# A hybrid trunk kernel on one core: routing the expert heads as a stream of its own beside the mixer

## The chip, the cores and the metric

The kernel runs on one core of one Trainium2 chip. The metric is the device time of one launch in microseconds (us); smaller is better. A core has a matrix engine (TensorE, "PE" in the profile; its weight loads are "PEld"), a vector engine (VectorE, "DVE"), a scalar engine (ScalarE, "ACT"), GpSimd ("POOL"), which here does nothing but issue gathers, and SyncE ("SP"), which issues the weight transfers. Every engine works through its own list of instructions in order; semaphores tie the lists together. All transfers share 16 DMA engines.

## What is computed

A decoder trunk of two layers on one sequence of 256 tokens with 1024 features, in float32. Each layer adds a mixer and then a sparse expert block (PEER) to the stream `h`:

```python
def reference(x, attn_norm, ffn_norm, ...):
    h = x
    for layer in range(DEPTH):
        hn = rmsnorm(h, attn_norm[layer])
        ...
        if layer % 2 == 0:
            mix = pool_attention_mixer(hn, ...)
        else:
            mix = ssd_mixer(hn, ...)
        h = h + mix.astype(h.dtype)
        ffn = peer_ffn(rmsnorm(h, ffn_norm[layer]), ...)
        h = h + ffn.astype(h.dtype)
    return h
```

The expert block, for a block of 128 tokens `xb`: 8 heads, each with a query of two halves; each half is scored against 128 keys; the best 16 of each half are combined into 256 candidates; the best 16 of those name the experts of the head.

```python
s = jnp.einsum('nhie,ike->nhik', q, keys)
top_s, top_i = lax.top_k(s, PEER_TOPK)
cand_s = (top_s[:, :, 0, :, None] + top_s[:, :, 1, None, :]).reshape(...)
best_s, best_pos = lax.top_k(cand_s, PEER_TOPK)
idx = jnp.take_along_axis(cand_i, best_pos, axis=-1)
gate = jax.nn.softmax(best_s, axis=-1)
u = expert_u[idx]
act = jax.nn.gelu(jnp.einsum('nhkd,nd->nhk', u, xb))
coef = (gate * act).astype(xb.dtype)
return jnp.einsum('nhk,nhkd->nd', coef, expert_v[idx])
```

So each token picks 8 x 16 = 128 of 16384 experts, and for each of them a row of `expert_u` and a row of `expert_v` must be fetched.

## The kernel before

**Phases.** The 256 tokens are two blocks of 128 (one token a partition). There are four phases, (layer 0, block 0), (layer 0, block 1), (layer 1, block 0), (layer 1, block 1). Each has a *mixer* (pooling and attention in layer 0, `mixer0`; a state-space mixer in layer 1, `mixer1`), the *queries* of the 8 heads, the *routing* of the heads (top 16, candidates, top 16, expert numbers, gates), and then 128 *expert slots*. A slot is one expert of every token of the block.

**A slot.** POOL issues one indirect DMA (L418) that brings, for each of 128 tokens, a row of 2 x 1024 floats into one of 8 places of `ring`: 1.05 MB. DVE multiplies the first half with `hn` and sums it (`dot`, L1271). For every two slots ACT takes the gelu (L900), DVE multiplies with the gates (L1279), ACT makes two small diagonals (L907), and PE adds the weighted second halves into the banks `acc` (`sum_pair`, L743). Only then are the two places of the ring free for the gathers 8 slots on (semaphores `pairs_summed`). After the last slot DVE adds `acc` to `h` (L1298), tells `acc_read`, and PE may begin the next phase's sums.

**Beside the slots.** While phase p's slots run, each engine also does the side work of phase p+1: after its part of slot n it goes on with the side program (`Side.upto`) up to the tick `pace(p, n)`. The side program of an engine is a generator that yields the tick at which each piece is due. `KNOTS` says which tick is reached at which slot; between knots the pace is linear. The mixer of phase p+1 works on the block of phase p-1, so it needs phase p-1's sum in `h`.

**Where the routing stands.** In the code before, DVE's `routing` is the tail of that one side program: queries and routing of a head take four ticks, the mixer and the first routed head have to be done by slot `KNOWN_BY` = 120, and the other seven heads are routed from there to slot `ROUTED_BY` (28, 20, 20, 44) of the phase whose experts they name. The next mixer starts only after that, because the buffers of the routing (`scores`, `cand`, `onehot`, `top_s` and others) lie in the same `scratch` as the mixer's.

**Weights.** SP streams 2 MB chunks into two places of `wbuf` as PE frees them. One chunk a layer is kept.

**Normalisation.** The mixer's norm (`norm` on DVE) multiplies by the gain row; PE transposes the result into `act` banks, ACT copies it to `hnT`. The gains are loaded four times as 128 x 1024 floats.

## Time and profile before

| | us |
|---|---|
| median of 3 runs | 1772.76 (1769.74 to 1774.85) |
| the profiled execution | 1769.74 |
| its span, first to last instruction | 1767.9 |

| engine | busy us | share of the span |
|---|---|---|
| PE | 1232.3 | 70% |
| DVE | 1193.6 | 68% |
| POOL | 606.5 | 34% |
| ACT | 495.8 | 28% |

The transfers sum to 667 MB, of which the gathers on queue 0 are 540.13 MB and the chunks on queue 1 are 124.50 MB. The profile cuts the span into 40 equal slices and gives for each the busy share of the engines and the GB/s that the DMA engines moved. It also gives the same for any stretch of time, lists each instruction with what ended the wait before it, and sums the waits by who waited for whom. An engine's busy share over the whole span is a mean over stages with different limits; the stretches tell more.

### The profile page before, as it was taken

To read this page: it belongs to the slowest core of one execution; us is meant where nothing else is said; L and a number is where in the kernel's file an instruction comes from. 1 tells how busy PE (TensorE), PEld (TensorE's weight loads), DVE (VectorE), ACT (ScalarE), POOL (GpSimd) and SP (SyncE) were. 2 spreads that over 40 slices of the span, in tenths; PEclk is the share of its full clock that TensorE was granted. 3 is DMA by queue.
4 is the path that set the end of the run, shared out by engine and by line. 5 is a ranking of instruction groups with operands and counts; after the bars stand their busy time and mean duration, and the time that the engine had idled before them with its cause. 6 is when DMAs were issued, how large, how long until landed. Compare 5 with 4: busy or idle time off the path is not lost.

```text
span 1767.9 us, 22280 instructions
## 1 busy us (share of the span) xinstructions
PE 1232.3 (70%) x7384; PEld 597.0 (34%) x7384; DVE 1193.6 (68%) x3381; ACT 495.8 (28%) x1139; POOL 606.5 (34%) x588
## 2 busy tenths in 40 slices
PE   6846687675766788696866559869885766655654
PEld 3533222222333466343233327634431333211111
DVE  2379856655889766767368987667854879945554
ACT  1123212411223344362112334334511213311111
POOL 1032253452422333333333223224333334355442
PEclk9978798897888899797988779979988869778776
DMA  8489799999989899898999679999989979999996
GB/s 339 155 355 361 300 414 421 422 424 417 415 346 364 325 412 424 353 418 353 423 406 387 271 298 401 424 399 374 421 370 422 418 313 398 409 403 422 421 421 270
DMA packets 84069, 666.97 MB, mean 377 GB/s; under 512 B 9376, under 2 KB 9520, under 8 KB 10880
## 3 DMA queue, kind: packets, MB, share of 16 engines
q0 software_dynamic: 74464, 540.13, 75.3%
q1 hardware_dynamic: 9216, 124.50, 17.0%
q8 instruction: 58, 0.95, 0.2%
q10 hardware_dynamic: 288, 1.05, 0.1%
q14 instruction: 43, 0.35, 0.1%
HBM read 664.59 MB, written 1.05 MB: 377 GB/s over the span
## 4 chain that ended last, share of the span: by engine, by line
PE 28%; DMA 28%; DVE 27%; issue 10%; ACT 5%; POOL 1%; POOLq 0%; ACTq 0%; DVEq 0%; SPq 0%; PEldq 0%
DMA ring<-in_experts,idx_now 27%; PE acc L743 14%; DVE ring L1271 9%; PE act_bank L490 4%; PE dve_bank L476 3%; DVE scratch L938 2%; PE act_bank L676 2%; ACT diag L907 2%; DVE scratch L1181 1%; DVE scratch L1182 1%; DVE scratch L1184 1%; DVE scratch L1180 1%; DVE h L1298 1%; ACT scratch L778 1%; DVE scratch L1183 1%
## 5 line engine op out<-in xcount | busy, mean ns | idle before, releaser
L1271 DVE CUSTOM_DVE_ANT_0 ring<-ring,hn 128x1024 f32<-128x1024 f32 x512 | 624.6, 1224 | 356.7 <-DMA ring<-in_experts,idx_now 338.9
L743 PE MATMUL acc<-ring,diag 64*64 64x512 f32 x4096 | 635.7, 748 | 318.9 <-ACT diag L907 309.5
L418 POOL DMA_INDIRECT ring<-in_experts,idx_now x512 | 579.2, 1131 | 787.0 <-PE acc L743 636.5
L743 PEld LDWEIGHTS acc<-ring,diag 64*64 64x64 f32 x4096 | 157.7, 158 | 670.5 <-ACT diag L907 430.1
L900 ACT ACTIVATE acts<-dots 128x2 f32<-128x2 f32 x256 | 52.0, 203 | 887.2 <-DVE dots L1271 877.9
L490 PEld LDWEIGHTS act_bank<-hnT,wbuf 128*128 128x128 f32 x1920 | 235.6, 203 | 80.3 <-issue 63.5
L490 PE MATMUL act_bank<-hnT,wbuf 128*128 128x128 f32 x1920 | 248.7, 290 | 18.9 <-DVEq L295 13.4
L907 ACT ACTIVATE diag<-cst,coefs 128x64 f32<-128x64 f32 x512 | 150.3, 340 | 226.7 <-DVE coefs L1279 174.6
L413 POOL COPY idx_now<-idx 128x8 uint32 x64 | 21.8, 341 | 324.7 <-PE acc L743 258.0
L778 ACT ACT_TABLE_LOAD x82 | 105.2, 1283 | 12.6 <-DMA rowc<-in_rows 8.0
L476 PE MATMUL dve_bank<-wbuf,scratch 128*128 128x512 f32 x192 | 93.2, 621 | 4.0 <-DMA wbuf<-in_weights 2.4
L725 PE MATMUL act_bank<-keysT,scratch 128*128 128x128 f32 x128 | 29.0, 363 | 95.4 <-issue 92.3
L900 ACT ACT_TABLE_LOAD x70 | 89.8, 1283 | 6.4 <-ACT scratch L778 0.7
L1279 DVE TENSOR_TENSOR coefs<-acts,gate 128x2 f32<-128x2 f32 x256 | 41.4, 162 | 60.7 <-ACT acts L900 50.1
L938 DVE TENSOR_TENSOR scratch<-scratch 128x512 f32<-128x512 f32 (+4 forms) x109 | 62.4, 573 | 13.0 <-ACTq L295 8.8
L778 ACT ACTIVATE scratch<-act_bank 128x512 f32<-128x512 f32 (+2 forms) x94 | 47.5, 506 | 65.4 <-PE act_bank L476 25.4
L725 PEld LDWEIGHTS act_bank<-keysT,scratch 128*128 128x128 f32 x128 | 22.0, 244 | 123.6 <-issue 123.6
L676 PE MATMUL act_bank<-wbuf,hnT 128*128 128x512 f32 x128 | 60.1, 602 | 0.0
L476 PEld LDWEIGHTS dve_bank<-wbuf,scratch 128*128 128x128 f32 x192 | 34.9, 196 | 64.2 <-issue 63.3
L1088 DVE SCALAR_TENSOR_TENSOR scratch<-scratch,colc 128x128 f32<-128x128 f32 x192 | 53.1, 345 | 0.0
L1271 DVE DVE_READ_ACCUMULATOR2_ANT dots<- 128x1 f32 x512 | 41.9, 82 | 0.0
L778 ACT ACTIVATE scratch<-scratch 128x512 f32<-128x512 f32 (+3 forms) x76 | 32.3, 425 | 23.8 <-DVEq L295 20.4
(112 smaller groups left out, 847.0 us busy)
## 6 DMA issues: line engine op xcount, KB each, us to landing
wbuf<-in_weights SPq DMA_DIRECT2D x56, 2048.0 KB
ring<-in_experts,idx_now POOLq DMA_INDIRECT x512
kept<-in_weights SPq DMA_DIRECT2D x2, 2048.0 KB, 15.0
gains<-in_gains SPq DMA_DIRECT2D x2, 512.0 KB, 12.5
scratch<-in_bias POOLq DMA_DIRECT2D x1, 1024.0 KB, 7.4
gains<-in_gains ACTq DMA_DIRECT2D x2, 512.0 KB, 10.7
out<-h SPq DMA_DIRECT2D x2, 512.0 KB, 8.1
scratch<-in_bands POOLq DMA_DIRECT2D x1, 768.0 KB, 5.1
```

The lines of the kernel that those rows point to most:

```text
L418: pool.indirect_dma_start(ring[:, s], None, io[f"experts{layer}"], bass.IndirectOffsetOnAxis(idx_now[:, j * RING + s:j * RING + s + 1], 0) ...
L476: ins = pe.matmul(out[:, 0:cols], lhsT[:, k], w[:, k], start=first and k == 0, stop=last and k == KD - 1)
L490: ins = pe.matmul(out[:, n * P:(n + 1) * P], w[:, k, j * P:(j + 1) * P], hnT[:, k], start=k == 0, stop=k == KD - 1)
L676: ins = pe.matmul(out_z, hnT[:, k], w[:, k], start=k == 0, stop=k == KD - 1)
L725: ins = pe.matmul(out[:, i * NK:(i + 1) * NK], qT[:, 2 * hd + i], keysT[:, layer, i], start=True, stop=True)
L743: last[rows] = pe.matmul(acc[rows][half][home:home + HALF_P], diag[part, n % DIAGS], ring[part, n % RING, D + half * CW:D + (half + 1) * C ...
L778: lane(act.activation(out, in_, func, **more), name)
L900: act.activation(acts[:, cols], dots[:, cols], ACT.Gelu).then_inc(sem("gelu_done"), 1)
L907: ins = act.activation(diag[:, (q * GROUP + s) % DIAGS], folded, ACT.Copy, scale=coefs[:, q * GROUP + s:q * GROUP + s + 1])
L938: lane(dve.tensor_tensor(out, in0, in1, op), name)
L1088: done = lane.start(dve.scalar_tensor_tensor(out, tiles[:, j, tap:tap + P], taps[:, t, tap:tap + 1], out, ALU.mult, ALU.add))
L1271: dve.tensor_tensor_reduce(out=ring[:, slot, 0:D], in0=ring[:, slot, 0:D], in1=hn[:, phase % NBLK], scale=1.0, scalar=0.0, op0=ALU.mult, o ...
```

## The change

It does seven things.

1. The routing leaves the side program. DVE and ACT now have two side streams: `beside` (mixer, `prepare`, queries) and `routes`. `routes` has four parts a head (top 16 of two halves; candidates; expert numbers; gates), and `ROUTE_DUE` says at which slot each is due: head k of a phase at 16k - 24, and its later parts 3, 6 and 9 slots on. A slot runs `beside` first and `routes` behind it.
2. The buffers of the routing get memory of their own. ACT may write the scores of a head only when the last phase's same head was taken (`scores_taken`).
3. The pace: the mixer starts at slot 0 of the phase before (14 in the first), is done by slot 92 (`MIXED_BY`), and the queries by slot 112 (`ASKED_BY`). Before the first slots of all, four heads are queried (one before), and one is routed, as before.
4. `add_experts` of phase p is done by DVE after the third dot of phase p+1, not after the last of p. DVE's side work of a phase starts behind it.
5. The gain of the mixer's norm is applied when DVE copies the transposed banks to `hnT`; ACT copies nothing there, and the banks are `dve` banks. Two of the four gain loads fall away.
6. `scratch` shrinks, so buffers of `mixer1` overlap in new ways: `y` lies over `x_rows`, the weighted `xdt` over `conv_in`, `decay` and `xT` (DVE waits for ACT's last two silus, `c_ready`, before it writes there, in block 0 alone).
7. `qk_sq` lies over `probs`.

```diff
-T_Q = 3
-T_TOP = T_Q + 3
-T_PART = 4
-T_FIRST = T_TOP + T_PART
-T_ROUTED = T_TOP + PH * T_PART
+T_Q, T_PART = 3, 4
+T_QUERIES = T_Q + T_PART * PH
...
+EARLY_HEADS = 4
+T_EARLY = T_END0 + T_Q + T_PART * EARLY_HEADS - 1
+QUERIED_BY = 14
+MIXED_BY, ASKED_BY = 92, 112
...
-ROUTED_BY = (28, 20, 20, 44)
-KNOWN_BY = 120
...
+ROUTE_PARTS = 4
+ROUTE_LEAD, ROUTE_STEP = 24, 3
+ROUTE_DUE = []
+for _phase in range(PHASES):
+    for _head in range(PH):
+        for _part in range(ROUTE_PARTS):
+            _due = _phase * SLOTS + _head * TOPK - ROUTE_LEAD + _part * ROUTE_STEP
+            ROUTE_DUE.append(max(_due, _part) if _head else _due)
...
+        def routes_due(phase, n):
+
+            return sum(due <= phase * SLOTS + n for due in ROUTE_DUE) - 1
...
-            def norm_transposes(b):
+            def norm_transposes(b, kind):
                 lane.need("hn_ready")
-                transposes(hn[:, b, 0:4 * P], 4)
-                transposes(hn[:, b, 4 * P:8 * P], 4)
+                transposes(hn[:, b, 0:4 * P], 4, kind)
+                transposes(hn[:, b, 4 * P:8 * P], 4, kind)
+                emptied(kind)
...
+                    if layer or b:
+                        lane.need("scores_taken")
...
-                dve.wait_ge(sem("gain_loaded0"), 16 * (layer + 1))
-                stt(hn[:, b], h[:, b], stat[:, 32:33], gains[:, 0], ALU.mult, ALU.mult)
+                ts(hn[:, b], h[:, b], stat[:, 32:33], None, ALU.mult)
                 lane.tell("hn_ready")
+                yield 2
+                dve.wait_ge(sem("consts_loaded"), 16)
+                for n in range(2):
+                    part = slice(4 * n, 4 * n + 4)
+                    tt(hnT[:, part], banks_in.take().rearrange("p (k t) -> p k t", k=4),
+                       mixer_gain[:, layer, part].unsqueeze(2).to_broadcast([P, 4, P]), name="dve_emptied")
...
                 if b + 1 < NBLK:
-                    tt(y.rearrange(by_head, h=SH), xdt.rearrange(by_head, h=SH),
+                    lane.need("c_ready")
+                    lane.need("c_ready")
+                    tt(xdtw.rearrange(by_head, h=SH), xdt.rearrange(by_head, h=SH),
...
+            def experts(phase, beside, routes):
+                first = phase * STEPS
+                for n in range(SLOTS):
+                    g = first + n // BODY
+                    dot(phase, g, n % BODY)
+                    if n == GROUP and phase:
+                        add_experts(phase - 1)
+                        if phase == PHASES - 1:
+                            lane.tell("out_ready")
+                    if n >= GROUP or not phase:
+                        beside.upto(pace(phase, n))
+                    routes.upto(routes_due(phase, n))
+                    if n % GROUP == GROUP - 1:
+                        coefficients(phase, g, n % BODY // GROUP)
```

The order of the instructions at three places. DVE, where phase (layer 0, block 1) ends and phase (layer 1, block 0) begins, before (`ring,dots<-ring,hn` is a dot, `coefs` the gates, `h<-h,acc` the sum of the experts, MAX to MAX_INDEX and what follows the routing):

```order
L1260 RECIPROCAL stat<-stat 128x1
L942 TENSOR_SCALAR gate<-scratch,stat 128x16
L1279 TENSOR_TENSOR coefs<-acts,gate 128x2
L1298 TENSOR_TENSOR h<-h,acc 64x512 x8
L1271 ISA ring,dots<-ring,hn 128x1024
L1271 ISA dots 128x1
L1180 MAX scratch<-scratch 128x8 x2
L1181 MAX_INDEX scratch<-scratch 128x8 x2
L1182 MATCH_REPLACE scratch<-scratch 128x128 x2
L1183 MAX scratch<-scratch 128x8 x2
```

And now, the same place (the rows on `hn,stat` and `stat` at the end are the mean square and the inverse root of the mixer's norm, which goes on below them):

```order
L966 TENSOR_SCALAR gate<-expd,stat 128x16
L1310 TENSOR_TENSOR coefs<-acts,gate 128x2
L1302 ISA ring,dots<-ring,hn 128x1024
L1302 ISA dots 128x1
L1323 TENSOR_TENSOR h<-h,acc 64x512 x8
L989 ISA hn,stat<-h 128x1024
L989 ISA stat 128x1
L966 TENSOR_SCALAR stat<-stat 128x1 x3
L969 SCALAR_TENSOR_TENSOR stat<-stat 128x1
```

The sum of the experts has moved behind the third dot, and the norm of the next mixer stands right behind it, where a head's top 16 stood.

PE at the start of the side work of (layer 1, block 0), before (`acc<-ring,diag` are the pairs, eight rows a pair; `cst,hn` the transposes of the norm):

```order
L743 MATMUL acc<-ring,diag 64x512 x24
L498 MATMUL act_bank<-cst,hn 128x128 x8
L743 MATMUL acc<-ring,diag 64x512 x8
L476 MATMUL dve_bank<-dtw,hnT 128x32 x8
L743 MATMUL acc<-ring,diag 64x512 x8
L490 MATMUL act_bank<-hnT,kept 128x128 x16
```

And now:

```order
L768 MATMUL acc<-ring,diag 64x512 x72
L525 MATMUL dve_bank<-cst,hn 128x128 x8
L768 MATMUL acc<-ring,diag 64x512 x8
L503 MATMUL dve_bank<-dtw,hnT 128x32 x8
L768 MATMUL acc<-ring,diag 64x512 x8
L517 MATMUL act_bank<-hnT,kept 128x128 x24
```

The transposes now come right behind the last pair of the old phase and ahead of the first pair of the new one; before, they stood some twenty slots into the phase.

DVE in the scan of `mixer1` for (layer 1, block 1), before (`scratch<-dve_bank,scratch 128x128 x4` are the arguments of the decays, the 128x256 rows gather a group's output):

```order
L1120 TENSOR_SCALAR scratch<-dve_bank,scratch 128x128 x4
L1279 TENSOR_TENSOR coefs<-acts,gate 128x2
L1271 ISA ring,dots<-ring,hn 128x1024
L1271 ISA dots 128x1
L938 TENSOR_TENSOR scratch<-dve_bank,scratch 128x256
L938 TENSOR_TENSOR scratch<-scratch 128x256
L938 TENSOR_TENSOR scratch<-scratch,dve_bank 128x256
```

And now:

```order
L1151 TENSOR_SCALAR scratch<-dve_bank,scratch 128x128 x4
L1244 TENSOR_TENSOR cand<-top_s 128x128
L966 TENSOR_SCALAR cand<-top_s 128x8
L1211 MAX best<-cand 128x8
L1212 MAX_INDEX best_pos<-best,cand 128x8
L1213 MATCH_REPLACE cand<-best,cand 128x136
L1214 MAX best<-cand 128x8
L1215 MAX_INDEX best_pos<-best,cand 128x8
L966 TENSOR_SCALAR expd<-best 128x16
L1310 TENSOR_TENSOR coefs<-acts,gate 128x2
```

The candidates of a head now stand inside a step of the scan, between the decays and the gates.

## Rows read from the trace of the kernel before

**Rows 1.** The page: span, GB/s in 40 slices, bytes
```profile
span 1767.9 us, 22280 instructions
...
GB/s 339 155 355 361 300 414 421 422 424 417 415 346 364 325 412 424 353 418 353 423 406 387 271 298 401 424 399 374 421 370 422 418 313 398 409 403 422 421 421 270
DMA packets 84069, 666.97 MB, mean 377 GB/s; under 512 B 9376, under 2 KB 9520, under 8 KB 10880
```

**Rows 2.** Busy time by stretch: engines' us and instructions, PE clock, DMA share, GB/s
```profile
core 0: us, PE busy (x) PEld busy (x) DVE busy (x) ACT busy (x) POOL busy (x), PEclk, DMA share, GB/s
118.00:229.00 111.00, 74.64 (x463) 36.93 (x466) 95.95 (x354) 34.95 (x81) 34.98 (x36) 0.80 0.88 343
484.00:617.00 133.00, 88.10 (x592) 49.62 (x594) 111.38 (x394) 40.57 (x91) 38.32 (x38) 0.81 0.87 345
948.00:1081.00 133.00, 87.47 (x588) 49.38 (x590) 110.94 (x391) 40.72 (x91) 37.96 (x38) 0.80 0.81 316
1405.00:1555.00 150.00, 96.73 (x616) 43.98 (x616) 126.02 (x414) 44.38 (x113) 60.03 (x60) 0.81 0.93 373
1576.00:1735.00 159.00, 91.23 (x512) 20.93 (x512) 84.06 (x160) 25.18 (x97) 78.07 (x71) 0.76 1.01 421
1745.00:1768.00 23.00, 10.46 (x48) 2.22 (x48) 10.74 (x18) 1.81 (x7) 0.00 (x0) 0.52 0.31 129
```

**Rows 3.** Timeline of DVE, dots around one routed head: start, us, instruction
```profile
987.72 1.22 DVE L1271 CUSTOM_DVE_ANT_0 ring<-ring,hn 128x1024 f32<-128x1024 f32 x1
...
995.42 1.22 DVE L1271 CUSTOM_DVE_ANT_0 ring<-ring,hn 128x1024 f32<-128x1024 f32 x1
...
1000.34 1.23 DVE L1271 CUSTOM_DVE_ANT_0 ring<-ring,hn 128x1024 f32<-128x1024 f32 x1 [0.19 <-DVE idx L1240]
...
1002.24 1.22 DVE L1271 CUSTOM_DVE_ANT_0 ring<-ring,hn 128x1024 f32<-128x1024 f32 x1
```

**Rows 4.** Timeline between the phases (0, 1) and (1, 0): sum, gathers, first pair
```profile
967.40 5.71 DVE L1298 TENSOR_TENSOR h<-h,acc 64x512 f32<-64x512 f32 x8 [4.85 <-PE acc L743]
...
969.33 0.93 POOL L418 DMA_INDIRECT ring<-in_experts,idx_now  x1 [0.30 <-issue]
...
981.63 3.49 PE L743 MATMUL acc<-ring,diag 64*64 64x512 f32 x16 [5.80 <-ACT diag L907]
...
986.42 1.46 POOL L418 DMA_INDIRECT ring<-in_experts,idx_now  x1 [0.81 <-POOL idx_now L413]
```

**Rows 5.** Timeline of the norm ahead of the second layer-1 mixer
```profile
1046.71 1.22 DVE L965 CUSTOM_DVE_ANT_0 hn<-h 128x1024 f32<-128x1024 f32 x1
...
1050.28 1.29 DVE L945 SCALAR_TENSOR_TENSOR hn<-h,stat,gains 128x1024 f32<-128x1024 f32 x1
...
1056.17 1.21 PE L498 MATMUL act_bank<-cst,hn 128*128 128x128 f32 x8
```

**Rows 6.** DVE's waits, 617:710, 741:822, 1201:1284, 259:424: us, times, longest
```profile
DVE ring L1271 <- DMA ring<-in_experts,idx_now: 28.3, 16, 3.9
...
DVE ring L1271 <- DMA ring<-in_experts,idx_now: 9.0, 4, 4.6
...
DVE ring L1271 <- DMA ring<-in_experts,idx_now: 2.3, 3, 0.9
...
DVE ring L1271 <- DMA ring<-in_experts,idx_now: 58.5, 38, 5.0
```

**Rows 7.** Two stalls inside the first layer-1 mixer: stretches, then timeline rows
```profile
710.00:741.00 31.00, 16.32 (x92) 8.86 (x92) 22.68 (x42) 8.05 (x17) 9.94 (x9) 0.70 0.83 325
822.00:845.00 23.00, 18.94 (x96) 8.21 (x96) 14.10 (x27) 3.75 (x14) 7.74 (x8) 0.80 0.73 288
...
722.41 2.29 DVE L938 TENSOR_TENSOR scratch<-scratch 128x2048 f32<-128x2048 f32 x1
...
724.09 2.07 PE L626 MATMUL dve_bank<-scratch 128*128 128x128 f32 x8 [14.21 <-ACTq L295]
...
824.49 1.97 PE L498 MATMUL dve_bank<-cst,scratch 128*128 128x128 f32 x8 [9.22 <-DVEq L295]
```

201 lines of the change are left out of this document (99 added, 102 removed).

## The prediction

> **What bounds the kernel now.** I read the transfers first, over the whole span, then by stretch, then the waits. The span is 1767.9 us and 667 MB move in it, with slices near 420 GB/s that are separated by lower ones [rows 1]. In the quiet stretch from 1576 to 1735 us, where nothing stands beside the slots, the rate is 421 GB/s with the DMA engines' share at 1.01, and DVE is busy 84 of 159 us [rows 2]: there the transfers are the limit. A gather is 1.05 MB (128 rows of 8 KB), so a slot costs 1.05/0.421 = 2.49 us at that rate. At 421 GB/s all 667 MB take 1584 us; the other 184 us of the span are rate that was lost. So the question for each stretch is how many GB/s are missing, and a loss is its length x (1 - rate/421).
>
> The four stretches in which the routing of seven heads is packed lose most [rows 2]: 118 to 229 us, 111 x (1 - 343/421) = 20.6; 484 to 617, 133 x (1 - 345/421) = 24.0; 948 to 1081, 133 x (1 - 316/421) = 33.2; 1405 to 1555, 150 x (1 - 373/421) = 17.1. Together 94.9 us. DVE is busy 83 to 86% in them, and that is all it can do: around one head, four dots follow one another at 987.72 and 995.42, 1000.34 and 1002.24 [rows 3], which is 14.52 us for four slots instead of 4 x 2.49 = 9.96, with no wait for a transfer. Four dots at 1.23 are 4.9 of it and two gate products some 0.3 (an estimate), so a head costs DVE 9.3 us. In these stretches DVE is the bound.
>
> What is not in them: the tail, 1745 to 1768 us, loses 23 x (1 - 129/421) = 16 us [rows 2]; two stalls inside each layer-1 mixer lose 31 x (1 - 325/421) = 7.1 and 23 x (1 - 288/421) = 7.3 us in the first [rows 7], and I take the second's for the same; the rest, some 45 us, is mostly the start, before there is a gather. The change leaves all of these in place.
>
> **The change part by part.** *The packed routing goes: -94.9.* Head k is now due at slot 16k - 24 with its parts three slots apart. 9.3 us over 16 slots is 0.58 us a slot; with the dot and half a gate product (1.3) that is 1.9 us against 2.49 of transfer. So where nothing else stands beside the slots (phase 3, and the start of phase 0 from slot 4 on) the transfers should set the pace throughout. I count the four losses as gone and put back what the same work costs where it now stands.
>
> *The phase boundary: +8, +8, +1.* The norm of the mixer and the sum of the experts now stand in one place. From the end of the third dot, DVE does the sum (5.7 us, [rows 4]) and the norm (from 1046.71 to the end of the product at 1050.28 + 1.29, 4.9 us, [rows 5]); PE transposes (1.2, [rows 5]); DVE copies two banks with the gain (two products of 512 columns, at the 0.71 that each of the eight sums took, [rows 4]: 1.4). Only then comes PE's first pair of the new phase; from its start to the next gather's issue took 981.63 to 986.42, 4.8 us [rows 4]. That is 18.0 us without a free place in the ring. Five gathers are still on the way when the third dot ends, 5 x 2.49 = 12.5 us of transfer, so the queue is dry for 5.5 us and until a gather has started again. I take 8, between 4 and the whole 17.1 us that lay between two issues before (969.33 to 986.42, [rows 4]), nearer to the first because before, no dot of the new phase had been done by then. This holds ahead of both layer-1 mixers. Ahead of phase 3 there is no mixer, the chain ends 7.5 us earlier, and the transfers cover it: 1.
>
> *The start: +3, and the norm of (0, 1) at slot 15: +2.* Head 1 is still routed in slots 0 to 3, so the first four slots stay at 3.6 us; eight gathers are on the way then. Three more heads are queried ahead of the first slot, on PE and ACT alone; DVE's gates of head 0 wait for ACT behind them, while the first gather is landing. For the norm PE waits from slot 16 to DVE's slot 18 with pairs queued behind it, which five gathers on the way cover. Both are estimates from the loss that remains if one gather comes late.
>
> *Routing beside the mixers: +14.* This is hidden where DVE otherwise waits for gathers. In layer 0's mixer (259 to 424 us, 56 slots) DVE waited 58.5 us for them, and 56 x 0.58 = 32 us of routing fit in. In the convolution (617 to 710, 24 slots) it waited 28.3, and 14 fit in. In the scan (741 to 822 and 1201 to 1284, 24 slots, 22 now) it waited 9.0 and 2.3 [rows 6], and 22 x 0.58 = 12.8 do not fit: 3.8 and 10.5 us more. If DVE's other waits shrink instead it is 0; if they grow as much, 28.
>
> *The two stalls inside a layer-1 mixer: +10.* At the end of the convolution PE waited 14.21 us for ACT's last silu [rows 7], with pairs queued behind; no part of a head falls on slots 34 to 39, so it stays as it is. But DVE now waits for that silu too, in block 0: PE was released at 724.09, DVE went on at 722.41 [rows 7], so 2 us. At the end of the scan PE waits for `y_ready` (9.22 us, [rows 7]); the expert numbers of head 5 are due at slot 62, right there, and cost DVE 1000.34 - 995.42 - 1.23 = 3.7 us [rows 3], plus the gates three slots on: I take 4 in each layer-1 mixer, between 0 and 9.
>
> *Two gain loads go: -2.5* (2 x 0.52 MB at 421 GB/s). The product with the gain moves from a 1024-column instruction to the two copies, which were ACT's; ACT is busy 28% and no chain of the four stretches ends on it. I cost this at nothing beyond the boundary above. The memory of the routing's own costs no time; it is what lets the mixer begin at slot 0.
>
> The sum: 1767.9 - 94.9 + 17 + 5 + 14 + 10 - 2.5 = 1716.5 us of span. The profiled execution took 1.8 us more than its span and is the fastest of three runs, 3.0 under the median; I forecast **1718 us**, 3.1% under the median.
>
> **A rule against it.** The rate in the quiet stretch is 421 GB/s, and slices of 44 us reach 424 [rows 1, 2]. The Trainium skill ("DMA: Bandwidth & Descriptors", Specifications) gives a core about 358 GB/s of HBM as its limit. By that the mean of 377 over the span would already be above what can be had and the change could bring nothing; the trace disagrees with it, in every slice of 420 and more, and its number decides.
>
> **The rivals.** *The boundary and the mixers give more of it back: 1746.* The boundaries cost 17 each, since the transposes stand ahead of the first pair in PE's list whatever DVE has done (+18), and the stall at the end of the scan doubles its extra (+10). For it: PE's list, and that a stall there already empties the queue. Against it: five gathers are on the way at the boundary, none of which had been used before.
>
> *Less is given back: 1688.* The scan takes the routing in its other waits (-14), the expert numbers hide behind PE's transposes (-8), the boundaries cost 4 (-8). For it: the scan's steps also wait for ACT and PE, and DVE can route in such a wait only if a part happens to stand there. Against it: so little of the second scan was a wait for gathers (2.3 of 83 us, [rows 6]) that the parts can hardly vanish in it.
>
> *Slower: DVE becomes the bound of whole mixers.* Under the mixers lie 4.9 + 5.75 + 5.75 heads (78, 92 and 92 slots), 16.4 x 9.3 = 152 us of DVE. If none of it hid, the span would be 1716.5 - 14 + 152 = 1854; it is slower than before from the point where 47% does not hide; at 60% it is 1796. For it: each part of a head stands ahead of the gate product of its slot, and a late gate holds diagonal, pair and gather. Against it: 87 us of waiting for gathers in the two mixer stretches named above, where only 46 are needed.
>
> *No change: the transfers are the limit in the packed stretches too*, and the rate is low there for a reason of its own; 1770. Against it: DVE did not wait there, and the share of the DMA engines was 0.81 to 0.93 [rows 2]. The rule above would end here.
>
> **How the numbers follow.** The forecast has 0.52, the smaller gain 0.20, the larger 0.14, no change 0.04, slower 0.10. A measurement of this kernel tells about 0.3% from no change, 5 us. So faster is 0.85 (the first three, less 0.01 for a smaller gain that goes on to nothing), the same 0.05, slower 0.10. The range takes in the forecast and both neighbours with their bounds: 1684 to 1756.
>
> **What would show it.** If the steps are right, the stretches after each boundary run at 400 GB/s and more from some 25 us on, phase 3 runs at 420 throughout with 2.49 us a slot, and the first gather is issued no later than before. Between the seventh and the ninth gather of a phase ahead of a layer-1 mixer there is a hole of about 18 us in POOL's issues, with some 8 us of dry queue. DVE's waits for gathers fall in the layer-0 mixer and the convolution and all but vanish in the scan. The prediction would be wrong if the rate fell under 400 GB/s over a whole convolution (DVE is the bound after all), if DVE waited for `scores_ready` or `best_exp` between slots, or if a hole at a boundary were 25 us long.

## The result

The changed kernel takes 1746.2 us (median of four; 1744.9 to 1754.8) against 1771.3 us for the kernel before (median of four, three of them the runs given above). The ratio is 0.989, 95% interval 0.986 to 0.992; the two medians stand at 0.986. The forecast was 1718 us. So the change gains 25 us by the medians and some 20 by the ratio, where 55 were forecast: right in sign and inside the range, but less than half of the size.

The page of the changed kernel, span and GB/s in 40 slices, to set against [rows 1]:

```profile
span 1744.9 us, 22273 instructions
...
GB/s 329 161 337 386 384 422 397 397 421 364 422 420 240 423 422 324 403 329 425 396 414 421 311 396 423 371 380 354 387 421 389 422 387 423 421 421 421 416 421 262
```

The long troughs of before are gone and shorter ones stand in other places. I cut the span at the dots of certain slots, and give for each stretch the busy time of the engines, PE's granted clock, the DMA engines' share and the rate (the columns are those of [rows 2]). A loss is again length x (1 - rate/421).

```profile
165.90:187.40 21.50, 17.70 (x86) 6.63 (x87) 11.97 (x26) 3.64 (x14) 5.84 (x7) 0.77 0.67 266
374.20:429.60 55.40, 37.80 (x256) 23.85 (x260) 34.56 (x102) 13.14 (x35) 18.51 (x16) 0.78 0.92 374
510.50:542.30 31.80, 19.70 (x92) 10.69 (x93) 22.05 (x54) 7.47 (x17) 6.41 (x8) 0.52 0.64 253
542.30:575.10 32.80, 31.36 (x266) 23.50 (x264) 27.49 (x99) 13.25 (x25) 10.16 (x11) 1.00 0.91 342
641.80:703.40 61.60, 48.49 (x244) 23.41 (x245) 49.27 (x127) 27.03 (x47) 19.60 (x18) 0.81 0.88 352
703.40:761.90 58.50, 44.40 (x246) 20.81 (x244) 50.47 (x139) 32.00 (x49) 20.10 (x18) 0.92 1.00 408
761.90:783.30 21.40, 18.27 (x92) 6.97 (x96) 13.38 (x29) 3.75 (x14) 8.28 (x9) 0.82 0.60 234
837.80:891.80 54.00, 40.12 (x280) 24.61 (x284) 34.60 (x101) 13.30 (x37) 16.82 (x16) 0.84 0.96 394
967.60:1027.20 59.60, 45.95 (x356) 31.38 (x356) 49.31 (x148) 20.65 (x42) 16.91 (x18) 0.86 0.82 321
1095.40:1213.96 118.56, 90.28 (x488) 43.06 (x488) 103.97 (x278) 56.81 (x92) 40.58 (x36) 0.88 0.96 384
1214.00:1235.10 21.10, 17.58 (x92) 6.81 (x96) 13.31 (x29) 3.75 (x14) 8.17 (x9) 0.85 0.61 230
1289.50:1342.40 52.90, 39.26 (x276) 23.96 (x276) 34.43 (x101) 12.96 (x35) 17.16 (x16) 0.87 0.97 395
1408.80:1430.60 21.80, 13.86 (x80) 3.68 (x80) 16.12 (x33) 3.75 (x14) 7.67 (x9) 0.63 0.90 357
1430.60:1712.60 282.00, 161.25 (x884) 39.63 (x888) 195.42 (x539) 60.94 (x186) 131.28 (x127) 0.72 1.01 420
```

Read the last line first: in the fourth phase 282 us run at 420 GB/s with routing beside every slot, where 150 us ran at 373 before [rows 2]. The transfers set the pace there, as the first step said. The Trainium skill ("HBM Reference", Specifications (TRN2)) says that a core that streams alone measures about 425 GB/s; the 420 here agree with that sentence, and not with the rule of the Trainium skill that the prediction weighed.

The prediction counted 94.9 us as gone and put some back. This is what it put back, place by place, beside what the table shows:

| place | forecast, us | measured, us |
|---|---|---|
| start of the first phase | 3 | 0.9 (103 to 166 us, at 415 GB/s) |
| norm of block 1, layer 0 (slots 16 to 24 of the first phase) | 2 | 7.9 |
| inside the layer-0 mixer | 0 | 4.1 (259 to 321 us, at 393 GB/s) |
| opening of the queries, three phases | 0 | 6.2 + 3.5 + 3.3 = 13.0 |
| boundaries (slots 0 to 16) | 8 + 8 + 1 = 17 | 12.7 + 6.2 = 18.9; 14.2; 3.3; together 36.4 |
| layer-1 mixers from slot 32 to 72, with the stalls that were there before | 2 x 14.4 + 14 + 10 = 52.8 | 10.1 + 1.8 + 9.5 and 10.4 + 9.6: 41.4 |
| sum | 74.8 | 103.7 |

The difference, 28.9 us, is the whole of what the span missed (1744.9 - 1716.5 = 28.4). So the first term, -94.9, holds, and what failed are the terms put back: the boundaries by 19, the queries' opening by 13, the norm at slot 15 by 6, the layer-0 mixer by 4; the layer-1 mixers were priced 11 too high.

**One boundary, read row by row.** Timeline of the changed kernel between the first phase and the second; the first column is the start, the second the duration, in brackets the wait before and what ended it:

```profile
517.03 0.94 POOL L445 DMA_INDIRECT ring<-in_experts,idx_now  x1 [0.30 <-issue]
...
533.25 0.96 POOL L445 DMA_INDIRECT ring<-in_experts,idx_now  x1 [0.81 <-POOL idx_now L440]
...
539.98 1.57 POOL L445 DMA_INDIRECT ring<-in_experts,idx_now  x1 [4.53 <-PE acc L768]
...
548.33 0.94 POOL L445 DMA_INDIRECT ring<-in_experts,idx_now  x1 [5.53 <-PE acc L768]
...
525.43 1.97 PE L525 MATMUL dve_bank<-cst,hn 128*128 128x128 f32 x8 [10.51 <-DVEq L311]
528.26 3.69 PE L768 MATMUL acc<-ring,diag 64*64 64x512 f32 x16 [0.86 <-DVE hnT L962]
531.89 3.62 PE L503 MATMUL dve_bank<-dtw,hnT 128*128 128x32 f32 x16
535.44 3.69 PE L768 MATMUL acc<-ring,diag 64*64 64x512 f32 x16
539.06 6.54 PE L517 MATMUL act_bank<-hnT,kept 128*128 128x128 f32 x48
545.52 1.95 PE L768 MATMUL acc<-ring,diag 64*64 64x512 f32 x16
```

The forecast chain is there to the microsecond: the third dot ends at 515.14, the next gather is issued at 533.25, 18.1 us later (forecast 18.0). Two things the forecast did not have follow. First, the cover is smaller: five gathers had not landed when that dot ended, but by the bytes of the gather queue only 3.9 MB of them were still to move, less than four gathers, 9.3 us at 421 GB/s and not 12.5. The queue moves nothing from 525.9 to 534.9 us, and the first gather behind the hole lands 12.6 us after the last ahead of it (538.89 and 526.29), not 2.5. Second, the queue does not recover at once. Two gathers are 5.0 us of transfer, but they are now issued at 533.25, 539.98 and 548.33, because PE has `dtw` (3.62 us) and then 48 matmuls of the first convolution chunk (6.54) between its pairs. From 510 to 541 us it also has only the lower of its two clock levels (1.2 GHz; 0.52 granted over 510.5 to 542.3), already for the pair ahead of its 10.51 us of waiting: a pair takes 3.69 instead of 1.95.

**Why the first two boundaries differ.** They have the same instructions and holes of the same length (16.2 us between two issues), but lose 18.9 and 14.2. The granted clock parts them. Slots 0 to 8 of the third phase in the changed kernel, then of the second and the third phase in a run that leaves the boundary as it is (the queries' opening without its waits, below):

```profile
967.60:997.40 29.80, 17.30 (x117) 10.58 (x118) 22.11 (x54) 7.47 (x17) 6.27 (x8) 0.71 0.67 268
...
513.80:544.10 30.30, 17.81 (x117) 10.64 (x117) 22.04 (x54) 7.47 (x17) 6.27 (x8) 0.72 0.66 259
...
965.80:997.60 31.80, 19.66 (x92) 10.66 (x93) 22.05 (x54) 7.47 (x17) 6.41 (x8) 0.52 0.62 251
```

In that run it is the third phase that has 0.52 there, and it loses 18.7 in slots 0 to 16; the second, at 0.72, loses 14.9. With the runs of the copies, of the queries over 30 slots and without routing there are ten such boundaries: four at 0.52 to 0.59 lose 18.4 to 18.9, six at 0.70 to 0.73 lose 13.3 to 14.9. In the changed kernel the higher level comes 25.8 us behind the third dot in the second phase and 15.9 in the third, after PE had waited 10.5 and 10.9 us for the norm in each. So some 4 us of a boundary go with the clock, and a difference of that size at one boundary between two runs is to be read beside the granted clock.

### The profile page after: what moved, and what is told of

It reads as the page before. It is cut to its first block, busy times and chain, and to the rows that moved or that the text cites. A ratio compares the mean times of both kernels' runs of the same rounds, so it can differ in the third digit from the quotient of the medians.

```text
span 1744.9 us, 22273 instructions
## 1 busy us (share of the span) xinstructions
PE 1236.7 (71%) x7384; PEld 598.7 (34%) x7384; DVE 1195.2 (68%) x3389; ACT 484.6 (28%) x1123; POOL 605.8 (35%) x588
## 4 chain that ended last, share of the span: by engine, by line
PE 32%; DMA 31%; DVE 22%; issue 8%; ACT 5%; POOL 2%; POOLq 0%; DVEq 0%; ACTq 0%; SPq 0%; PEldq 0%
DMA ring<-in_experts,idx_now 30%; PE acc L768 15%; PE act_bank L517 9%; DVE ring L1302 7%; PE dve_bank L503 3%; DVE scratch L962 2%; ACT diag L929 1%; POOL ring L445 1%; PE act_bank L702 1%; DVE scratch L1117 1%; DVE h L1323 1%; ACT L803 1%; ACT scratch L803 1%; PE act_bank L750 1%; DVE onehot L962 1%
## 5 line engine op out<-in xcount | busy, mean ns | idle before, releaser
L768 PE MATMUL acc<-ring,diag 64*64 64x512 f32 x4096 | 646.8, 763 | 343.0 <-ACT diag L929 327.5
L768 PEld LDWEIGHTS acc<-ring,diag 64*64 64x64 f32 x4096 | 162.3, 161 | 735.8 <-ACT diag L929 475.0
L517 PE MATMUL act_bank<-hnT,wbuf 128*128 128x128 f32 x1920 | 243.9, 287 | 22.8 <-ACT hnT L803 15.6
L517 PEld LDWEIGHTS act_bank<-hnT,wbuf 128*128 128x128 f32 x1920 | 231.7, 200 | 61.4 <-issue 61.1
L1310 DVE TENSOR_TENSOR coefs<-acts,gate 128x2 f32<-128x2 f32 x256 | 41.4, 162 | 82.0 <-ACT acts L922 72.2
L750 PE MATMUL act_bank<-keysT,scratch 128*128 128x128 f32 x128 | 23.3, 308 | 38.0 <-issue 29.8
L962 DVE TENSOR_TENSOR scratch<-scratch 128x512 f32<-128x512 f32 (+3 forms) x45 | 34.8, 773 | 11.3 <-ACTq L311 8.6
L525 PE MATMUL dve_bank<-cst,hn 128*128 128x128 f32 x32 | 7.8, 426 | 41.3 <-DVEq L311 41.3
L750 PEld LDWEIGHTS act_bank<-keysT,scratch 128*128 128x128 f32 x128 | 17.7, 200 | 49.5 <-issue 49.5
## 6 DMA issues: line engine op xcount, KB each, us to landing
gains<-in_gains SPq DMA_DIRECT2D x1, 512.0 KB, 12.4
```

Of the source, the lines that this page charges most:

```text
L517: ins = pe.matmul(out[:, n * P:(n + 1) * P], w[:, k, j * P:(j + 1) * P], hnT[:, k], start=k == 0, stop=k == KD - 1)
L750: ins = pe.matmul(out[:, i * NK:(i + 1) * NK], qT[:, 2 * hd + i], keysT[:, layer, i], start=True, stop=True)
L768: last[rows] = pe.matmul(acc[rows][half][home:home + HALF_P], diag[part, n % DIAGS], ring[part, n % RING, D + half * CW:D + (half + 1) * C ...
L962: lane(dve.tensor_tensor(out, in0, in1, op), name)
```

## The experiments

My theory after this reading: the boundary costs its hole (longer than forecast) and a recovery that PE's side work slows; the queries' opening costs hand-overs between PE, ACT and DVE. The rivals: it is DVE's work itself, wherever it stands; or the routing beside the mixers costs far more than the forecast's 14 us. All ratios are against the kernel before, run beside each (medians 1768 to 1772); the changed kernel's is 0.989 (0.986 to 0.992). Most executions of one kernel lie within some 5 us of their median, so smaller differences between the times of two runs say nothing, and each table is of one execution.

### The mixer six slots later

```diff
-    _from = QUERIED_BY if _phase == 1 else 0
+    _from = QUERIED_BY if _phase == 1 else 6
```

> Edit: ahead of both layer-1 mixers the mixer begins at slot 6 of the phase before instead of slot 0; everything else as changed. The changed kernel lost 18.9 us of transfer in the 16 slots behind the first of these boundaries and 14.1 behind the second. Theory A, the side work on PE stands ahead of the pairs (the norm's transposes ahead of the first pair, three ticks of the first convolution chunk between the next ones), so the sum and the norm become one hole of 16 us in the gathers: with the mixer at slot 6 the first pair follows the sum alone (5.7 + 4.8 = 10.5 us, under the 12.5 that five gathers cover), and the norm's chain (4.9 + 1.2 + 1.4 + 4.8 = 12.3 us) comes when the ring is full again: some 4 us lost at each boundary in place of 18.9 and 14.1, so 1746 - 25 = 1721, a little more if the mixer, in 86 slots instead of 92, loses elsewhere. Theory B, the loss is the work itself on DVE (sum, norm and three dots in a row, which has to be done wherever it stands): the two boundaries lose as much, spread over slots 0 to 24, and the time stays within 6 us of 1746.

Measured: 1734.9 us, ratio 0.981 (0.978 to 0.983), 11 us under the changed kernel where theory A had 25 and B at most 6. Slots 0 to 8 and 8 to 24 of the second and the third phase:

```profile
514.80:536.70 21.90, 11.99 (x65) 3.25 (x66) 19.91 (x47) 3.16 (x12) 7.78 (x9) 0.63 0.82 328
536.70:596.80 60.10, 52.81 (x383) 39.07 (x384) 44.57 (x146) 27.29 (x48) 18.56 (x17) 0.86 0.92 357
967.70:988.70 21.00, 10.55 (x64) 2.96 (x64) 19.39 (x46) 3.17 (x12) 7.43 (x8) 0.75 0.81 327
988.70:1045.10 56.40, 49.57 (x395) 36.72 (x396) 44.51 (x144) 27.29 (x48) 20.59 (x19) 0.94 0.96 381
```

Losses are 4.8 + 9.1 and 4.7 + 5.4 instead of 18.9 and 14.2. With the first pair right behind the sum, the sum costs 4.8; the norm and the opening of the convolution still cost 5 to 9 a few slots later. Half of A is right.

### A slower opening

```diff
     KNOTS.append((_slot + _from, START[_phase]))
+    if _phase > 1:
+        KNOTS.append((_slot + 2, START[_phase] + 2.5))
+        KNOTS.append((_slot + 12, START[_phase] + 7))
```

> Edit: ahead of the layer-1 mixers the opening is as in the changed kernel up to the copies of the transposed norm at slot 2, but from there to slot 12 the mixer goes on at 0.45 ticks a slot instead of 1.17, so that PE has about one row of the first convolution chunk between two pairs instead of three; the later chunks are given more of each slot instead. The changed kernel predicted 8 us of loss at each boundary (the hole in the gathers, less what is on the way) and showed 18.9 and 14.1. Theory A1, the hole itself costs the predicted 8 and the rest is the slow recovery behind it, PE's convolution products held between pairs: the first 16 slots lose 8 to 10 instead of 18.9 and 14.1, the time falls by 10 to 15 us, less what the denser later chunks lose. Theory A2, the hole alone costs it all: the first 16 slots still lose 17 and 13 and the time stays at 1746 or rises, since the convolution is denser later.

Measured: 1744.6 us, 0.986 (0.983 to 0.989). Slots 0 to 8 lose 11.7 and 11.6, slots 8 to 16 lose 2.7 and 2.3 (the changed kernel: 6.2 and 3.2), but slots 16 to 24, where the convolution is now denser, lose 4.7 and 5.0 that were nothing before. The recovery was moved, not saved, and the hole with what is left of the recovery takes 14, more than the forecast 8.

### Open, then pause

```diff
+    if _phase > 1:
+        KNOTS.append((_slot + 2, START[_phase] + 2.5))
+        KNOTS.append((_slot + 24, START[_phase] + 2.6))
...
```

> Edit: ahead of phases 2 and 3 the mixer opens as in the changed kernel (sum, norm, transposes and copies in slots 0 to 2) and then stands still until slot 24; the rest of it is squeezed into slots 24 to 92, so only the loss in slots 0 to 24 is looked at, not the time. It separates the hole in the gathers (16 us between two issues) from the recovery behind it. By the prediction's step (5 gathers on the way: 8 us) 0 to 24 lose 8; by the dry time that the trace of the changed kernel shows (first landing after the hole 10.5 us late, four on the way) 10 to 12, and the remaining 3 to 8 of the changed kernel's 14 to 19 are PE's convolution products between the pairs; if the hole alone makes all, 14 to 19 still.

Slots 0 to 8 and 8 to 24 of the second phase, then 0 to 8 of the third:

```profile
512.20:540.90 28.70, 15.36 (x88) 5.11 (x88) 21.18 (x50) 3.75 (x14) 7.13 (x9) 0.60 0.62 249
540.90:582.50 41.60, 21.28 (x116) 5.28 (x120) 29.18 (x84) 9.10 (x27) 18.55 (x20) 0.67 1.01 419
971.40:1000.80 29.40, 14.46 (x88) 4.85 (x88) 21.81 (x50) 3.75 (x14) 7.78 (x9) 0.71 0.64 255
```

This separates the two: the hole costs 28.7 x (1 - 249/421) = 11.7 and 11.6, and with nothing beside the slots behind it the rate is 419 at once (423 in the third phase), at a granted clock of 0.67 (0.78). POOL's issues behind the hole follow every 1.2 to 1.7 us (issues at 535.04, 536.70, 537.94 and on), not every 7. So of the 18.9 and 14.2 us, 11.7 and 11.6 are the hole and 7.2 and 2.6 the recovery under PE's side work, the longer one at the lower clock. (The whole took 1759.9 us; the squeezed mixer lost elsewhere.)

### The sum left out

```diff
-                for odd in range(2):
+                for odd in range(2) if phase == PHASES - 1 else ():
...
```

> Left out: VectorE's adding of the experts' sums to the stream at the starts of phases 1 to 3 (5.7 us each); the waits around it stay, and the later data differ. If a boundary costs its chain less what is on the way (18 us, 10 covered, 2.4 until a gather lands again), 5.7 us less of chain is 5.7 us less of loss at each of the two boundaries with a mixer, and about 3 ahead of phase 3: slots 0 to 16 lose 9 to 12 instead of 14 to 19, 1746 - 14 = 1732. If the loss is DVE's or PE's work in the opening slots and not the hole, nothing much changes: 1742 and up.

Measured: 1731.4 us, 0.979 (0.976 to 0.981), 14.8 less. Slots 0 to 8 and 8 to 16 of the second phase, 0 to 16 of the third, 0 to 8 of the fourth:

```profile
516.10:542.50 26.40, 19.59 (x95) 10.68 (x96) 16.68 (x47) 7.47 (x17) 7.41 (x8) 0.61 0.77 306
542.50:575.00 32.50, 31.12 (x264) 23.25 (x262) 27.45 (x98) 13.19 (x25) 10.13 (x11) 1.00 0.91 346
967.80:1022.70 54.90, 47.12 (x356) 31.73 (x356) 44.02 (x142) 20.74 (x42) 17.79 (x18) 0.85 0.90 349
1404.10:1423.60 19.50, 10.62 (x68) 2.68 (x69) 11.09 (x26) 3.75 (x14) 8.59 (x9) 0.82 1.01 421
```

Slots 0 to 8 lose 7.2 instead of 12.7, the recovery behind them 5.8 for 6.2, the third phase 9.4 instead of 14.2, the fourth nothing instead of 3.3. What is taken off the chain comes off the hole one for one (5.7 of work, 5.5 and 4.8 of loss): the rest of the chain, 12.4 us, alone uses up the cover of 9.3. Ahead of the fourth phase the same 5.7 us of sum cost 3.3, because there alone the cover takes part of it.

### The sum at the end again

```diff
-                    if n == GROUP and phase:
-                        add_experts(phase - 1)
...
+                add_experts(phase)
...
```

> Edit: the sum of the experts goes back behind the last dot of its phase, where it stood before; the mixer still begins with the next phase. Theory A (a boundary costs what the chain from the last free place to the next first pair takes, less about four gathers on the way, which the trace of the changed kernel showed, not five): the sum now waits for the last pair (gate, diagonal, pair: 4 to 5 us) with DVE idle, then 5.7 us, three dots 3.7 and then the norm: at the two boundaries with a mixer the chain grows by about 5, ahead of phase 3 from 3 to some 12 us lost; together 18 us more, 1764. Rival B, the sum behind two dots only moved the same work: 1746 within 4.

Measured: 1758.7 us, 0.994 (0.992 to 0.996): 12.5 more than the changed kernel, where 18 were expected. Slots 0 to 16 lose 19.8 and 18.3, the first slots of the fourth phase 15.0 x (1 - 201/421) = 7.8. Against the table of the changed kernel, beginning the sum behind the third dot is worth 0.9, 4.1 and 4.5 us at the three boundaries. The 0.9 compares unlike clocks: slots 0 to 8 have 0.68 granted here and 0.52 there. Against the same boundary at 0.71 and 0.72 (14.7 and 14.9 us in the runs of the copies and of the queries' opening) it is 5, and the three together are 13.6, where the times differ by 12.5.

### The queries' opening without its waits

```diff
-                norm_transposes(b, "act")
+                lane.need("hn_ready")
+                transposes(hn[:, b, 0:4 * P], 4, "act")
+                transposes(hn[:, b, 4 * P:8 * P], 4, "act")
+                yield base + 2
+                emptied("act")
...
```

> Edit: only the opening of the queries is changed, in all phases: PE waits for ScalarE's copies of the transposed norm one tick later than it transposes; VectorE does the mean square one tick after the product with the gain instead of right behind it; ScalarE issues its load of the second layer's gains in the middle of the queries instead of at their opening. The changed kernel lost 6.1, 3.5 and 3.3 us of transfer in slots 88 to 104 of the first three phases (the prediction had counted nothing there). Theory A, PE is held at its transposes by ScalarE, which stands behind the gate product of dots that VectorE only reaches after the 4.9 us of the norm, and pairs are queued behind it: the loss falls to about 1 in each phase, 9 us less, so 1737. Theory B, the loss there is VectorE's own work (norm and routing of a head together), which is only moved: 1744 to 1748.

Measured: 1747.1 us, 0.988 (0.985 to 0.990); the same slots lose 6.4, 3.3 and 2.0. Theory A failed: that wait was not the one. The trace of this run shows the next one, some ten microseconds on (ACT, then PE, then POOL):

```profile
406.10 0.20 ACT L924 ACTIVATE acts<-dots 128x2 f32<-128x2 f32 x1 [3.49 <-DVE dots L1305]
406.21 0.36 ACT L807 ACTIVATE scratch<-act_bank 128x256 f32<-128x256 f32 x1
...
407.66 3.62 PE L517 MATMUL act_bank<-hnT,wbuf 128*128 128x128 f32 x16
411.21 2.64 PE L772 MATMUL acc<-ring,diag 64*64 64x512 f32 x16
...
414.73 0.94 POOL L445 DMA_INDIRECT ring<-in_experts,idx_now  x1 [9.77 <-PE acc L772]
```

ACT's copy of a query tile (406.21) stands behind the gelu of a pair whose dot DVE did late (it had expert numbers to work out before it); PE waits for that copy, then has 3.62 us of the next tile, and only then the pair at 411.21, for which POOL waits 9.77 us. Each tile goes PE, ACT, PE, and each hand-over stands in line behind slot work on the other engine. DVE, whose late dot begins this, is itself busy 18.2 of the 20 us from 391 to 411.

### The queries over 30 slots

```diff
-MIXED_BY, ASKED_BY = 92, 112
+MIXED_BY, ASKED_BY = 96, 126
```

> Edit: the mixer has slots up to 96 instead of 92, the queries slots 96 to 126 instead of 92 to 112. In the changed kernel slots 112 to 128 run at 421 GB/s with nothing of the mixers beside them, and slots 88 to 104 lose 6.1, 3.5 and 3.3 us in the first three phases. The run before this one with the waits taken out of the opening lost as much there (6.4, 3.3 and 1.9). Theory A, what costs there is that PE, ACT and DVE hand 35 ticks of side work to one another in 20 slots, each handing over behind a gelu of a pair whose dot is late: with 30 slots for it the loss falls to about a third, 8 us less, and the stalls inside the mixers, with 4 slots more, stay or shrink by 2 to 4: 1735. Theory B, it is the norm's 4.9 us and a head's routing on DVE at the opening, which pace doesn't change: 1746 within 3.

Measured: 1727.4 us, 0.976 (0.974 to 0.979): 19 less, more than either theory had. The queries of the first three phases (slots 88 to 104 of each; behind them the rate stays at 418 to 419):

```profile
374.60:422.70 48.10, 29.56 (x174) 11.99 (x173) 34.61 (x102) 10.81 (x30) 17.00 (x16) 0.75 0.95 389
...
820.70:869.80 49.10, 36.44 (x196) 16.52 (x192) 34.73 (x101) 11.05 (x31) 16.84 (x16) 0.82 1.01 421
...
1270.20:1319.70 49.50, 34.67 (x204) 14.75 (x200) 34.73 (x101) 10.95 (x31) 17.68 (x16) 0.86 1.01 420
```

The later phases' 3.5 and 3.3 us are gone, of the first phase's 6.2 there are 3.7 left. The norm's 4.9 us on DVE are still there, so they alone do not make the loss. That it is the pace of the hand-overs is not shown apart from another cause: the opening also moved from slot 92 to slot 96, against heads whose parts stay where they were, and further below the same 30 slots with most heads two slots later lose 1.9 and 2.9 again. The other gain is in the layer-1 mixers, which were given four slots more: slots 32 to 72 lose 11.1 and 14.1 instead of 21.4 and 20.0, 16 us where 2 to 4 were expected.

### The copies one tick earlier

```diff
-                yield 2
+                yield 1
                 dve.wait_ge(sem("consts_loaded"), 16)
```

> Edit: VectorE's two copies of the transposed norm are due one tick earlier, with the transposes on PE. Where a mixer opens at more than one tick a slot nothing moves by it; where the first phase's mixer opens (block 1, layer 0, slots 15 to 18, 0.65 ticks a slot) they move from slot 18 to slot 16. The changed kernel lost 7.9 us of transfer in slots 16 to 24 there, where 2 were predicted. Theory A, PE is blocked from its transposes to VectorE's slot 18, with pairs queued behind it that the dots of slots 17 and 18 themselves wait for: the loss falls to about 3 and the time to 1741. Theory B, it is the 4.9 us of the norm on VectorE and not the place of the copies: 1746 within 2.

Measured: 1746.3 us, 0.987 (0.984 to 0.990). The stretch at slots 16 to 24 loses 18.9 x (1 - 308/421) = 5.1 instead of 7.9, which the total does not show. PE still waits 10.42 us for the norm there, with the pair of slots 14 and 15 queued behind its transposes. In the changed kernel that wait is

```profile
165.77 1.97 PE L525 MATMUL dve_bank<-cst,hn 128*128 128x128 f32 x8 [10.44 <-DVEq L311]
```

and POOL issues nothing between 157.60 and 176.08: a hole as at a boundary.

### The routing packed again

```diff
             _due = _phase * SLOTS + _head * TOPK - ROUTE_LEAD + _part * ROUTE_STEP
+            if _phase:
+                _due = _phase * SLOTS + _head * 4 - 12 + _part
```

> Edit: only the due times of the heads' routing are changed: ahead of phases 1 to 3 the eight heads are due 4 slots apart, from 12 slots ahead of the phase to slot 20 of it, with the parts of a head in four slots in a row, as before the change; phase 0 keeps its spread. Everything else is as changed (mixer from slot 0, own memory, early sum). Theory A (the prediction's terms: packed, three boundaries lose 24.0, 33.2 and 17.1 us; spread, the parts cost the mixers some 14 and 8 us instead, measured nearer to 11 and 9): 74 - 20 = 54 us more, 1800. Rival B, the packed stretches were low for another reason than DVE's routing, which the other parts of the change took away: 1746 to 1755. Rival C, packed routing on top of the sum, the norm and a convolution already beside it: 75 us more or worse, 1820 and up.

Measured: 1829.4 us, 1.034 (1.032 to 1.036): 83 more than the changed kernel, as rival C had it. Around the first two boundaries:

```profile
494.00:642.40 148.40, 98.98 (x632) 61.87 (x636) 132.81 (x497) 52.02 (x95) 41.58 (x36) 0.75 0.71 265
976.00:1156.80 180.80, 125.57 (x884) 84.19 (x884) 153.89 (x557) 64.99 (x118) 47.12 (x47) 0.82 0.76 295
```

DVE is busy 89% and 85% (92% around the third, 104.49 of 113 us at 281 GB/s): the bound of the packed stretches of before [rows 2] is back, on top of the sum, the norm and a convolution. With the spread undone, the rest of the change makes the kernel 3.4% slower than it was before: a mixer from slot 0 pays only with the routing spread. Adding up the prediction's terms gave 54 of these 83, because they priced each place by itself.

### The routing left out

```diff
+                if layer or b:
+                    ...
+                    lane(dve.tensor_copy(idx[:, ...], idx[:, ...]))
+                    lane.tell("idx_ready")
+                    ...
+                    return
                 yield 0
                 lane.need("scores_ready")
```

> Left out: the routing of the heads of the last three phases on DVE (top-16s, candidates, expert numbers, gates: 9.3 us a head); their expert numbers and gates are copied from the other block's, so as many rows are gathered; the waits between the engines stay. It prices the routing that the changed kernel spreads beside the mixers. By the prediction's terms: 14 us in the scans, 8 in the expert numbers at the end of the scans: 22 less, 1724. By the losses read from the trace of the changed kernel (2 and 5.6 in the scans, 5 inside the layer-0 mixer, about 2 and 4 more at the ends of the scans, some of the queries' 13): 15 to 25 less, 1721 to 1731. By the rival that DVE bounds whole mixers: 60 less, under 1690. If under 8 less, the routing was hidden and all losses are of hand-overs.

Measured: 1715.2 us, 0.970 (0.968 to 0.972): 31 less than the changed kernel, more than the 22 and the 15 to 25, half of the rival's 60. Slots 32 to 48 and 64 to 72 of the second phase (48 to 64 between them run at 423 GB/s), then 32 to 64, 64 to 72 and the queries' opening (88 to 104) of the third:

```profile
634.00:691.40 57.40, 43.71 (x240) 21.78 (x238) 41.28 (x86) 26.16 (x47) 21.56 (x18) 0.85 0.93 369
...
748.30:769.40 21.10, 17.57 (x92) 6.83 (x96) 13.00 (x27) 3.75 (x14) 9.20 (x9) 0.85 0.82 327
...
1079.20:1188.20 109.00, 88.74 (x498) 43.93 (x496) 87.93 (x197) 56.32 (x92) 41.23 (x37) 0.92 1.00 414
1188.20:1209.20 21.00, 17.78 (x92) 6.87 (x96) 13.10 (x27) 3.75 (x14) 10.48 (x10) 0.84 0.85 334
1264.60:1315.00 50.40, 40.42 (x286) 24.79 (x287) 27.27 (x62) 13.35 (x37) 16.08 (x16) 0.88 1.01 422
```

Losses in the mixers are 7.1, 0, 4.7 and 1.8, 4.3: 17.9 instead of 41.4. So the routing costs the layer-1 mixers 23.5 us, where the forecast had 14 + 8 = 22. The ends of the scans (64 to 72) lose 4.8 and 5.3 less, against a forecast of 4 each. What is left, 17.9, is less than the 28.8 of before [rows 7, and the second taken for the same]: with the routing out of its way the mixer's own stalls are smaller at the new pace, and this the forecast did not have. The slower rival (152 us of routing not hidden) is far off. The queries' opening loses 2.2 and 0 in the second and third phase instead of 3.5 and 3.3, so most of that loss needs the routing beside it. (The first phase routes its own heads here too and tells nothing of this.)

### Together, and two slots that cost 29 us

The first is the version that beats both kernels: the mixer from slot 6, the queries from 96 to 126, the copies a tick earlier.

> Edit: the mixers ahead of phases 2 and 3 begin at slot 6 (measured alone: 0.7% under the changed kernel), the mixer has slots up to 96, the queries up to 126, and the copies of the transposed norm are due a tick earlier. If the gains are of different places they add up: 1735 - 8 = 1727 by theory A of the queries' pace; 1734 by theory B.

Measured: 1718.5 us, 0.972 (0.970 to 0.974), 28 us under the changed kernel. The gains add up. Slots 0 to 24 now lose 7.6 and 7.9:

```profile
502.60:583.00 80.40, 61.26 (x468) 39.45 (x468) 64.28 (x191) 27.19 (x58) 29.33 (x27) 0.85 0.95 381
946.00:1023.00 77.00, 59.08 (x460) 38.56 (x452) 64.02 (x187) 26.87 (x56) 26.92 (x25) 0.84 0.95 378
```

Then I moved all the heads by two slots, to keep a head's long parts off the two stalls of the layer-1 mixer:

```diff
-ROUTE_LEAD, ROUTE_STEP = 24, 3
+ROUTE_LEAD, ROUTE_STEP = 22, 3
```

> Edit: the run with the mixer from slot 6, the queries up to slot 126 and the copies a tick earlier (1718), and the heads' routing due 22 slots ahead instead of 24. The ends of the convolution and of the scan now stand at slots 40 and 67; with the parts of a head at slots 10, 13, 0 and 3 of each sixteen (instead of 8, 11, 14 and 1) no long part falls on either. If the routing beside the two stalls costs 2 to 4 us each: 1718 - 8 = 1710; if the stalls are ACT's and PE's own (they were there before the change): 1718 within 3.

Measured: 1747.2 us, 0.987 (0.984 to 0.990): 29 us slower instead of 8 faster. One cause is plain in DVE's timeline at the start of the second phase, whose first dot begins at 509.24; this is the second:

```profile
514.16 1.23 DVE L1302 CUSTOM_DVE_ANT_0 ring<-ring,hn 128x1024 f32<-128x1024 f32 x1 [0.19 <-DVE idx L1272]
```

The expert numbers of head 1 now stand between the first two dots of the phase, 3.7 us ahead of the third dot and the sum, while the gathers that should cover the chain land. The first eight slots of the last three phases lose 6.4, 6.0 and 5.7 (4.3, 4.4 and 4.0 in the fast version). The next run gives heads 0 and 1 back their 24 slots:

```diff
+            _lead = ROUTE_LEAD if _head < 2 else 22
```

> Edit: the run that was 29 us slower than expected (heads due 22 slots ahead instead of 24), with head 0 and head 1 due 24 slots ahead again and heads 2 to 7 still 22. In that run the expert numbers of head 1 (3.7 us) stand in slot 0 of a phase, between its first two dots and ahead of the sum; the prediction counted a part at one price wherever it stands. Theory A, the part's place at the boundary is what costs: it puts the third dot and the sum later while the gathers on the way land, 3.8 and 7.2 us more loss in slots 0 to 16: back to about 1730 by the boundaries (11 + 4 less), the rest of the 29 us (slots 16 to 24 and the queries, 1 to 4 each) being the other heads' places. Theory B, it is the places of all parts in the mixers: 1742 to 1747.

Measured: 1742.3 us, 0.984 (0.979 to 0.989). The boundary gives back a little (the first eight slots of the last three phases lose 4.6, 4.0 and 2.9), the rest stays: theory B for the most part. Slots 0 to 24 of the second and third phase still lose 13.9 and 13.5 against 7.6 and 7.9 of the fast version, and slots 88 to 104 lose 1.9 and 2.9 where that had under 0.6. Why two slots make this in the opening of the convolution is not settled; which part of a head meets which step of the convolution was not tried one by one.

The last run adds the queries' opening without its waits to the fast version.

> Edit: the fastest run so far (mixer from slot 6, queries over slots 96 to 126, copies a tick earlier: 1718) with the queries' opening without its waits as in the third run. Where the queries had 20 slots that edit gave nothing; its trace showed PE held behind ACT's copies of later query tiles, not of the norm. Theory A, with 30 slots the hand-overs no longer bind and the opening itself is what is left (3.6 us in the first phase, under 0.5 in the others): 1714 to 1718. Theory B, the edit puts the mean square on another slot, and nothing is gained: 1718 to 1722.

Measured: 1720.7 us, 0.973 (0.968 to 0.977): the same as without.

## Where the prediction was right and where it failed

- **What bounds the kernel, and the packed routing: right.** The fourth phase runs at 420 GB/s, and packing again costs 83 us. The 94.9 us are accounted for to a microsecond by the table above. "Transfers limit" and "DVE bounds whole mixers" are out.
- **The phase boundary: the step that failed.** Its mechanism was right (18.1 us of chain for 18.0), its size was not: 18.9 + 14.2 + 3.3 for 8 + 8 + 1. The hole takes 11.7 because 3.9 MB were left to move (9.3 us) and not five gathers (12.5), and 7.2 and 2.6 more are recovery, the larger one at the lower clock. The prediction treated the ring as full again as soon as one gather was issued. The rival of 1746 had the boundaries at 17 and named PE's list as the reason. Its reason came out in part: the transposes ahead of the first pair make the hole, the side work behind them the rest. Its other half, a doubled stall at the end of the scan, did not come, so that its time was met is luck: the queries and the norm at slot 15 cost what it had there.
- **The queries' opening and the norm at slot 15: put at nothing, and at 2.** The change moves the whole of the queries into 20 slots, and the prediction gives no term and no reason for that. They cost 13.0, with hand-overs between PE, ACT and DVE that stand in line behind slot work, begun by dots that are late behind DVE's norm and routing. The two are not parted: the run with 30 slots took 9 of the 13 away, and leaving the routing out took 4.6 of the later phases' 6.8. For the norm at slot 15 the prediction saw PE's wait and let five gathers cover it; the hole is 18.5 us long and costs 7.9.
- **Inside the layer-0 mixer: 4.1 where all was to be hidden.** No run settles what costs there.
- **Routing beside the mixers and the two stalls: 22 forecast, 23.5 measured.** The agreement of the sums is luck. The scans took 6.2 where 14 were forecast, their ends 10.1 for 8, and the ends of the convolutions 7.1, where no part of a head was due and I said it would stay as it is. The stalls themselves, taken over at 28.8, are 17.9.
- **The start:** 0.9 for 3. **The gain loads:** 665.9 MB for 667.0, as forecast.
- **The forecast itself:** by its own sum 1718 is the profiled execution; with the 3.0 to the median it would have been 1721.
- **What would show it:** the hole in POOL's issues was 16.2 us with 9.1 dry (forecast 18 and 8). Stretches behind the boundaries were not at 400 GB/s from 25 us on (342 from 542 to 575): this was the sign that the recovery had been left out.

## What to carry to other kernels

A queue of transfers that runs dry is not healed when the first transfer is issued again: price the hole by the bytes that are left to move when the stalled engine starts on the chain, and add the slots in which side work still stands between the steps that free its places; look at the granted clock before two such holes are compared. Side work that goes back and forth between engines is priced by its hand-overs and what stands ahead of each in the other engine's list, not by busy shares over the span; giving it and the mixer more slots was worth more here (19 us) than taking out any single wait. And spread work has a phase: two slots of shift cost 29 us, most of them from a cause that stays open.

## What was not expected of the hardware

The load of the second layer's gains is one issue on ACT, and it held ACT's queue for 3.17 us, with the diagonals of a pair behind it, which start at 401.48 after 3.32 us of idle time:

```profile
398.19 3.17 ACTq L894 DMA_DIRECT2D gains<-in_gains  x1
```

The prediction spoke of the bytes of the gain loads alone. That the place of the issue costs time is not shown: in the run that moved it to the middle of the queries the opening lost as much (6.4 for 6.2).
